# Cross-attention's opening reordered: prompt tile 0 first, sample tile after the first memory keys, seven staging buffers for the memory's outputs

### What does this kernel compute?

```python
def memory_kv(mem, g, w_kv):
    bsz, m, _ = mem.shape
    k, v = jnp.split(rms_norm(mem, g) @ w_kv, 2, axis=-1)
    return k.reshape(bsz, m, X_HEADS, X_HD), v.reshape(bsz, m, X_HEADS, X_HD)

def cross_attend(h, mk, mv, w_q, w_o):
    bsz, L, _ = h.shape
    q = (h @ w_q).reshape(bsz, L, X_HEADS, X_HD)
    s = jnp.einsum('blhd,bmhd->bhlm', q, mk).astype(jnp.float32) * (X_HD ** -0.5)
    p = jax.nn.softmax(s, axis=-1).astype(mv.dtype)
    o = jnp.einsum('bhlm,bmhd->blhd', p, mv).reshape(bsz, L, D_MODEL)
    return o.astype(h.dtype) @ w_o

def trunk(x, mem_k, mem_v, ...):
    for l in range(DEPTH):                      # 2
        ...                                     # mixer of the layer
        h = rms_norm(x, p['norm_cross'][l])
        x = x + cross_attend(h, mem_k[l], mem_v[l], p['xa_w_q'][l], p['xa_w_o'][l])
        h = rms_norm(x, p['norm_ffn'][l])
        ff, conv_state = conv_ffn(h, ...)
        x = x + ff
```

### What does the change do?

The sample tile's norm and queries move from the first place to the second: after tile 0's queries, around the first group of memory keys. Tile 1's norm comes before key groups 1 to 3, and its queries before the value groups 4 to 7. The staging buffers grow from three to seven. The four new ones lie in half of the place of the output weights `x_wo` (the memory's input `m_memT` lies in the other half), so the load of these weights also waits for the stores out of the four. The first three items' exponentials wait for the last stores out of the three buffers that they share.

```diff
@@ buffers
+    MR = 7
-    m_st = [nc.alloc_sbuf_tensor_at(f"s_m_st{i}", [P, 512], F32, offset=(ar.at + 31) // 32 * 32 + 2048 * i) for i in range(3)]
+    m_st = [nc.alloc_sbuf_tensor_at(f"s_m_st{i}", [P, 512], F32, offset=(ar.at + 31) // 32 * 32 + 2048 * i if i < 3 else keep.at + 24576 + 2048 * (i - 3)) for i in range(MR)]
-    st_kv = [sg(f"st_kv{i}", None) for i in range(3)]
+    st_kv = [sg(f"st_kv{i}", None) for i in range(MR)]
-    x_order = [x_last] + list(range(x_last))
+    x_order = [0, x_last] + list(range(1, x_last))
@@ def x_walk
-        norm(0), mn(), q(0), norm(1), q(1)
-        for g in range(8):
+        norm(0), mn(), q(0), norm(1)
+        mkv(0), q(1), norm(2)
+        mkv(1), mkv(2), mkv(3), q(2)
+        for g in range(4, 8):
             mkv(g)
-            if g == 3 and NTX > 2:
-                norm(2)
-        if NTX > 2:
-            q(2)
         score(0)
@@ def pool_x
                 pool.wait_ge(memn_ok.at(l))
+                for i in range(3, MR):
+                    pool.wait_ge(st_kv[i].at(l, i))
                 pool(G.dma_start(out=x_wo[:], in_=I["wo"][l].rearrange("k p n -> p k n"))).then_inc(*ld_wo.dma(l))
@@ def sp_x
-            sp(Y.dma_start(out=out, in_=src)).then_inc(*st_kv[g % 3].dma(l, g))
-        for g in (5, 6, 7):
-            sp.wait_ge(st_kv[g % 3].at(l, g))
+            sp(Y.dma_start(out=out, in_=src)).then_inc(*st_kv[g % MR].dma(l, g))
+        for g in range(1, 8):
+            sp.wait_ge(st_kv[g % MR].at(l, g))
@@ def act_mn
-        act.wait_ge(ss_ok.at("x", l, x_last))
+        act.wait_ge(ss_ok.at("x", l, x_order[0]))
@@ def dve_mkv
-        if g >= 3:
-            dve.wait_ge(st_kv[g % 3].at(l, g - 3))
+        if g >= MR:
+            dve.wait_ge(st_kv[g % MR].at(l, g - MR))
         dve.wait_ge(kv16_ok.at(l, g))
-        dve(V.tensor_copy(m_st[g % 3][:], bank("mkv", l, g))).then_inc(*kvo_ok.done(l, g))
+        dve(V.tensor_copy(m_st[g % MR][:], bank("mkv", l, g))).then_inc(*kvo_ok.done(l, g))
@@ def act_x_exp
-                g = 6 + i if i < 2 else 5
-                act.wait_ge(st_kv[g % 3].at(l, g))
+                act.wait_ge(st_kv[i].at(l, 7 if i == 0 else i))
```

More of the change, by code:

```diff
@@ L738, in sp_x @@
                 out = O["mem_kT"][l][2 * g:2 * g + 2].rearrange("k p m -> p k m")
-                src = m_st[g % 3][:, :].rearrange("p (k m) -> p k m", k=2)
+                src = m_st[g % MR][:, :].rearrange("p (k m) -> p k m", k=2)
             else:
                 out = O["mem_v"][l][g % 2][:, 512 * (g // 2 - 2):512 * (g // 2 - 2) + 512]
-                src = m_st[g % 3][:]
+                src = m_st[g % MR][:]
             sp.wait_ge(kvo_ok.at(l, g))
-            sp(Y.dma_start(out=out, in_=src)).then_inc(*st_kv[g % 3].dma(l, g))
-        for g in (5, 6, 7):
-            sp.wait_ge(st_kv[g % 3].at(l, g))
+            sp(Y.dma_start(out=out, in_=src)).then_inc(*st_kv[g % MR].dma(l, g))
+        for g in range(1, 8):
+            sp.wait_ge(st_kv[g % MR].at(l, g))
         sp.wait_ge(kv_ok.at(l, 7))
```

### Where does the old version spend its time?

How to read it: one execution, slowest core, us unless ns; L and a number is a source line. 1 busy time by engine, 2 the same in 40 slices (tenths; PEclk the granted TensorE clock), 3 DMA queues, 4 the chain that set the end, 5 groups by cost and what they waited for, 6 DMA issues and landing times.

```text
span 2773.0 us, 39439 instructions; the slowest of 8 cores (2752.8 to 2773.0 us)
## 1 busy us (share of the span) xinstructions
PE 2158.7 (78%) x14868; PEld 1159.1 (42%) x14868; DVE 1834.0 (66%) x3292; ACT 1359.6 (49%) x2547; POOL 682.1 (25%) x1307
## 2 busy tenths in 40 slices
PE   4788406237579889999997889885779989999994
PEld 2665303123334334444443656564334434444441
DVE  3666594775233488988897565553233598898896
ACT  3676323123332385555554565653243465555555
POOL 1344263551011022122221222321111022212210
PEclk9888757668799999999998999997889999999997
DMA  9111200021699332033125221116695222202103
GB/s 197 41 52 41 43 0 5 1 39 19 101 155 121 52 57 34 14 46 46 24 31 82 68 61 54 54 31 99 104 146 77 51 46 46 38 9 46 24 1 136
DMA packets 157231, 159.01 MB, mean 57 GB/s; under 512 B 9184, under 2 KB 127600, under 8 KB 157040
## 3 DMA queue, kind: packets, MB, share of 16 engines
q0 software_dynamic: 97296, 101.25, 26.0%
q1 hardware_dynamic: 59744, 55.24, 6.8%
HBM read 229.68 MB, written 28.02 MB: 93 GB/s over the span
## 4 chain that ended last, share of the span: by engine, by line
PE 50%; DVE 27%; ACT 10%; issue 6%; DMA 3%; POOL 3%; SPq 0%; DVEq 0%; POOLq 0%; ACTq 0%
PE bank L463 11%; PE bank L1219 8%; PE bank L480 6%; DVE s_cc L558 5%; PE bank L983 4%; PE bank L830 4%; PE bank L1619 3%; DVE s_x L578 3%; DVE s_cc L560 3%; PE bank L1264 3%; PE bank L325 2%; ACT s_x_sq L307 2%; DVE s_x_h L333 1%; DVE s_c_S L1359 1%; PE bank L2555 1%
## 5 line engine op out<-in xcount | busy, mean ns | idle before, releaser
L463 PE MATMUL bank<-s_f_h,s_wup 128*128 128x512 bf16 (+1 forms) x3520 | 662.8, 348 | 44.8 <-DVE s_x L578 42.7
L463 PEld LDWEIGHTS bank<-s_f_h,s_wup 128*128 128x128 bf16 x3520 | 302.8, 99 | 398.3 <-DVE s_x L578 51.3
L527 ACT COPY s_ext<-bank 128x512 f32<-128x512 f32 (+1 forms) x440 | 222.5, 506 | 301.7 <-PE bank L463 301.4
L480 PE MATMUL bank<-s_yb,s_wdn 128*128 128x512 bf16 (+1 forms) x1760 | 334.9, 346 | 28.4 <-ACT s_cc L530 24.4
L558 DVE SCALAR_TENSOR_TENSOR s_cc<-s_ext,s_cw,s_cc 128x512 f32<-128x512 f32 (+1 forms) x440 | 287.3, 653 | 72.5 <-ACT s_cc L530 65.6
L530 ACT ACTIVATE s_cc<-bank,s_cb,s_cw 128x512 f32<-128x512 f32 (+1 forms) x440 | 312.4, 712 | 0.0
L560 DVE SCALAR_TENSOR_TENSOR s_cc<-s_ext,s_cw,s_cc 128x512 f32<-128x512 f32 (+1 forms) x440 | 289.7, 658 | 15.6
L436 POOL COPY s_tail<-s_ext 128x2 f32<-128x2 f32 x352 | 119.1, 338 | 711.6 <-ACT s_ext L527 711.1
L578 DVE TENSOR_TENSOR s_x<-s_x,bank 128x512 f32<-128x512 f32 (+1 forms) x480 | 246.9, 586 | 0.0
L480 PEld LDWEIGHTS bank<-s_yb,s_wdn 128*128 128x128 bf16 x1760 | 150.1, 99 | 204.5 <-ACT s_cc L530 33.6
L538 ACT ACTIVATE s_sa<-s_cc 128x512 f32<-128x512 f32 (+1 forms) x220 | 122.1, 555 | 121.6 <-DVE s_cc L560 121.6
(11 more groups left out here) (414 smaller groups left out, 3523.4 us busy)
## 6 DMA issues: line engine op xcount, KB each, us to landing
s_wup<-ffn_up POOLq DMA_DIRECT2D x20, 1024.0 KB, 13.6
s_x_kt<-kTc POOLq DMA_DIRECT2D x32, 512.0 KB, 13.2
s_x_vt<-vc POOLq DMA_DIRECT2D x32, 512.0 KB, 13.2
s_wdn<-ffn_dn POOLq DMA_DIRECT2D x10, 1024.0 KB, 21.9
s_x<-xT SPq DMA_DIRECT2D x8, 1024.0 KB, 26.8
s_wkv<-wkv POOLq DMA_DIRECT2D x8, 1024.0 KB, 23.0
s_c_sl<-st_gla SPq DMA_DIRECT2D x32, 256.0 KB, 3.2
gla_s<-s_c_sl SPq DMA_DIRECT2D x32, 256.0 KB, 2.3
```

The costliest lines, as they stand in the source:

```text
L463: i = pe(T.matmul(ps[:, :n], f_wup[r][:, k, half, 128 * j:128 * j + 128], f_h[ti][:, k, :], start=(k == 0), stop=(k == KD - 1)))
L480: i = pe(T.matmul(ps[:, :n], f_wdn[r][:, j, 128 * oc:128 * oc + 128], f_yb[si % 2][:, j, :n], start=(j == 0), stop=(j == gs - 1)))
L527: act(A.copy(ev[:, :, 2:L + 2], pv)).then_inc(*ext_ok.done(l, si, j, half))
```

### What were the times without the change?

| what | value |
|---|---|
| median time of 3 runs | 2771.79 us (2769.27 to 2972.87) |
| profiled execution: own time | 2774.76 us |
| profiled execution: span of the slowest core | 2773.0 us (cores from 2752.8) |
| PE busy | 2158.7 us, 78% |
| DVE busy | 1834.0 us, 66% |
| ACT busy | 1359.6 us, 49% |
| POOL busy | 682.1 us, 25% |
| chain that ended last, by engine | PE 50%, DVE 27%, ACT 10%, issue 6%, DMA 3%, POOL 3% |
| opening of cross-attention, layer 0 | 696 to 789 us of the span |
| opening of cross-attention, layer 1 | 1921 to 2015 us of the span |

### Faster or slower?

The kernel now needs 0.69% less time.

The changed kernel takes 2751.73 us (median of 4 runs), the kernel before 2770.99 us on the same chip. The ratio is 0.9931, 95% interval 0.9914 to 0.9947: 19 us less. The forecast was 2755 us. Ratios leave out the executions in which the cores of one die ran at a lower clock and took longer; medians hold them.

What follows compares the result with a forecast made beforehand. No engine fills the opening of cross-attention; a chain through all of them sets its length. Winning 8.5 us in layer 0 and the same in layer 1 gives 2771.8 - 17 = 2755 us, range 2745 to 2765.

Steps and rivals of the forecast that it cites:

- The hidden load and the sample tile's price: Cross-attention opening: memory's load and norm run under tile 0's norm (14.8 us) and queries (15.7); sample tile then adds 6.5 us.
- The catch: End of the opening: first exponentials wait for the last value group's store from buffer 0, 1.3 us of copies plus 9.7 us.
- The hope that this store might land in 5 us: Last value group's store, with only cached keys and values loading beside it: landing in 5 us wins another 5 us per layer.
- The gain per layer: Cross-attention opening, each layer: first exponentials start near 781 us instead of 789.3 in layer 0, so 8.5 us is won.
- tile 1's queries: Opening, between tile 1's norm and the values: two halves of 7 to 9.9 us, say 14.7 us, ending near 762.5.
- the end of the staging wait: Opening, tile 1's queries: seven buffers remove the staging copy's 9.70 us wait for a store.
- The way to slower: Attention after the opening: output weights wait for six stores, cached keys arrive late, 2776 us; over 2% slower given 0.01.

### Why was the prediction right?

**What made the kernel faster.** Prompt tile 0 now goes first, and its norm and queries need nothing of the memory. Before, ScalarE normed the small sample tile, waited for the load of the memory's norm (9.76 us from issue to landing), helped to norm the memory (706.40 to 715.24, 8.8 us), and only then began on tile 0. TensorE began tile 0's queries 33.4 us after that load was issued; now it begins after 14.4 us. So the memory's own norm made up almost half of the 19.0 us that left the path, and the load the other half. The sample tile, now behind tile 0, costs 6.1 us of it back. With tile 0 put ahead of the sample tile and nothing else changed, the kernel took 2745.13 us against 2769.30 us, a ratio of 0.9914, where the whole change had 0.9931. It is the main cause of the measured 19 us, and enough for all of it.

**The hidden load and the sample tile's price: right.** The forecast had tile 0's norm and queries run with the load and the memory's norm under them, and end 30.5 us into the opening; then came 6.5 us for the sample tile. The trace has 716.03 to 731.27, 30.4 us after the first squares at 700.85, and then 6.1 us.

**The catch was seen: right.** The forecast said that the last value group goes to buffer 0, under the first exponentials' output, so that the wait for a store does not leave but moves to the end, at 9.7 us. It took 9.96 and 8.96 us in the two layers. With that group staged in buffer 2 and nothing else changed, the opening shrank by a further 9 us, from 80.9 and 80.3 us to 72.1 and 71.2 us. The hope that this store might land in 5 us, as the output weights load later now, was not met: they were issued at 782.44, 8 us behind the store's start at 774.16, and the store still took 9.96 us.

**The gain per layer: low by 2 us.** Forecast 8.5 us, measured 10.1 and 10.5 us on the median core. From the slowest core before, whose rows the forecast used, to the slowest core after it was 10.2 us in layer 0. The step that was mis-sized is the time of the opening after the change. Its terms add up to 84.6 us, rounded to 85; from tile 0's first squares to the first exponentials the slowest core took 83.4 us. The term that was most off is tile 1's queries, put at 14.7 us, which took 13.8 us (752.12 to 765.88); the sample tile was put 0.4 us too long, and the rounding added 0.4 us. Tile 1's queries were put too long because half of them had run slowly before. In the kernel before, TensorE stood still between the two halves, waiting for the store:

```profile
767.88 7.08 PE L830 MATMUL bank<-s_x_h,s_wq 128*128 128x512 bf16 x32
...
779.00 9.87 PE L830 MATMUL bank<-s_x_h,s_wq 128*128 128x512 bf16 x32 [4.03 <-DVE s_m_st L803]
```

The same 32 matmuls took 2.8 us more after the wait; the granted clock was 0.82 from 770 to 789 us. Now both halves run through at the speed of the first (granted clock 0.98 from 744 to 772 us).

**The seven buffers: credited with part of the gain, and not needed for it.** The forecast took the end of the staging wait as part of the win. It is one only where the values come ahead of tile 1's queries, as they did before: there the seven buffers alone, in the old order, brought 12 us (ratio 0.9958, opening 84.4 us), and with tile 0 first and tile 1 in its old place they took the time from 2745.13 to 2736.2 us. In the new order the kernel with three buffers had a ratio of 0.9937 and an opening of 79.6 and 78.3 us, against 80.9 and 80.3 us with seven. The two parts do not add, since one store wait is left in either case. The forecast's sum did not separate them, and came out close because it followed the whole chain instead of adding up gains.

**The second move of the change brought nothing.** Tile 1's norm also moved ahead of the last three key groups, and its queries ahead of the values. That put the keys under the norm (7 us off the path) but the values on it (6.9 us), and left nothing between the last value group and the scores to cover its store. With tile 0 first, three buffers and tile 1 in its old place the opening was 79.9 and 77.9 us, the same within 0.4 us as with the move (79.6 and 78.3 us). With seven buffers and tile 1 in its old place it was 74.9 and 72.4 us and the time 2736.2 us (ratio 0.9881): there 14.0 us of queries cover most of the store.

**The way to slower: not taken here.** The rival was that the output weights, held up by six stores, push the cached keys behind them. By the diff they wait for four stores, those of groups 3 to 6, and GpSimd stood 7.75 us for the last of them. The weights are issued at 782.44, some 8 us after the last load of cached values, and land in 23.9 us in the median instead of 33.3. The rest of the attention took 182.2 and 182.0 us against 181.2 and 182.1 before. Once the opening is cut to 72 us, by staging the last value group in buffer 2, late keys appear: TensorE waits 5.15 us on the slowest core for a load of cached keys that took 29.1 us, and the rest grows to 185.8 and 185.0 us. Whether the output weights ahead of them delay them was not tested apart. This limit was met 9 us behind this one.

What stays open: the timed runs cannot tell the whole change from tile 0 first alone (0.9914 to 0.9947 against 0.9895 to 0.9934); that the latter is no worse rests on the stages too. Stages and timed runs do not always agree: with the new order and three buffers the stages give 23 us and the timed runs 17, with the last group in buffer 2 it is 31 and 23. That kernels of different chips compare by their ratios is taken for granted here.

### What carries over to other kernels?

At the start of a stage, give the engines first the largest work that depends on nothing loaded for the stage; here swapping two tiles was worth 24 us, where in each of two layers a load of 10 us and 9 us of norm behind it had stood in the way. When a buffer wait is removed, ask where the last transfer's wait goes, and keep some work between the last producer and whoever reuses the buffer. Test the parts of a change one by one: one part alone did as well as the whole, and with one other part it did better.

### What did the runs show of the hardware?

A store of 256 KB is not one price. The stores of the recurrent state land in 2.2 us in the median, those of the memory's values, the same size on the same queue, in 8.7 us, both in the changed kernel:

```profile
gla_s<-s_c_sl SPq DMA_DIRECT2D x32, 256.0 KB, 2.2
...
s_wo<-wo POOLq DMA_DIRECT2D x2, 2048.0 KB, 23.9
...
mem_v<-s_m_st SPq DMA_DIRECT2D x8, 256.0 KB, 8.7
```

The latter run where the loads of cached keys and values fill the DMA engines (share 1.05). The stores of the memory's keys show both prices in one kernel. In layer 0 the first was issued at 736.1, ahead of the first load of cached keys (747.29), and the other three from 752.5 on, behind it:

```profile
L745 SPq DMA_DIRECT2D mem_kT<-s_m_st x1: 383/383/383, 736.1 to 736.1; - x1
...
DMA to landing us min/median/max: 2.1/2.1/2.1
...
L745 SPq DMA_DIRECT2D mem_kT<-s_m_st x3: 383/714/977, 752.5 to 753.8; - x3
...
DMA to landing us min/median/max: 10.8/11.8/12.6
```

The three follow each other within 1.3 us, so part of their time may be for each other. With tile 0 first, tile 1 in its old place and seven buffers the median is 12.8 us. The Trainium skill, page "DMA: Bandwidth & Descriptors", section "Queues, rings and completion order", says that each DMA engine takes turns between the queues it has work for, packet by packet; the longer landing beside a filled software queue agrees with that, but no row here shows the turns themselves.

TensorE's clock fell in the hole that the store left: 0.61 granted over 18 us with 1.76 us of matmuls, after 0.98 in the 28 us before, at 26.31 us of matmuls; the next 40 us had 0.88. Eight matmuls of 512 columns took 3.60 us at the opening's start, after 5 us of idle time (0.45 us each), and 62 of them 13.76 us at tile 1's queries (0.22 us each), the levels of 1.2 and 2.4 GHz:

```profile
705.17 3.60 PE L325 MATMUL bank<-s_x_sq,s_ones 128*128 128x512 bf16 x8 [5.16 <-ACT s_x_sq L307]
...
752.12 13.76 PE L831 MATMUL bank<-s_x_h,s_wq 128*128 128x512 bf16 x62 [1.64 <-DVE s_x_h L333]
```

By the Trainium skill, page "TensorE: Matmul & The Clock Gate", section "What's actually happening", an idle engine is held at half rate and activity releases it; these rows agree. After the hole seven matmuls of the next norm took 3.21 us on the chain; at 0.22 us each they would have taken 1.5 us, so by this estimate the lower clock cost some 1.7 us there.
